# A decoder step with expert gathers: modulations between the conv's taps, first sums on GpSimd, x loaded ahead, samples normed once, v before u in each chunk

## What was changed

Modulations 4 to 7 are taken by VectorE between the taps of the first convolution, 8 and 9 behind them; TensorE makes 4 and 5 ahead of the keys. Modulations 10 and 11, and the weight tiles for them, come behind all query groups of the head, and VectorE takes them in slots 2 and 3. The pooling sums of blocks 0 and 1 are made by GpSimd. The loads of x for blocks 2 and 3 are issued earlier in SyncE's queue. The norm of the sample tokens runs on 32 rows rather than on four copies of them, its modulation comes in 16 transfers rather than 64, and the copies are made when h2 is loaded back. In each chunk GpSimd issues the v rows ahead of the u rows. Some steps in the slots stand elsewhere (the layer norm has five stages, the transposed numbers are read later).

```diff
 TILES = [("ada", n, h) for n in range(4) for h in range(2)] + HEAD + [("ada", n, h) for n in range(4, 10) for h in range(2)]
-TILES += [t for t in TAIL if t[0] == "out" or t[2] == 0] + [("ada", n, h) for n in (10, 11) for h in range(2)]
-TILES += [t for t in TAIL if t[0] == "q" and t[2]]
+TILES += TAIL + [("ada", n, h) for n in (10, 11) for h in range(2)]
 FIRST = len(TILES)
...
         out += [("top", *x, 0)] + [("exp", *w) for w in was] + [("top", *x, 1), ("top", *x, 2)] + [("nrm", *w) for w in was]
-        out += [("turn", w[1]) for w in was if w[0] == PARTS - 1] + [("top", *x, i) for i in range(3, PIECES)]
-    return out + [("gap", 1), ("exp", *todo[-1]), ("gap", 1), ("nrm", *todo[-1]), ("turn", todo[-1][1])]
+        last = [w[1] for w in was if w[0] == PARTS - 1]
+        out += [("turn", b) for b in last] + [("top", *x, i) for i in range(3, PIECES)] + [("turned", b) for b in last]
+    b = todo[-1][1]
+    return out + [("gap", 1), ("exp", *todo[-1]), ("turn", b), ("gap", 1), ("nrm", *todo[-1]), ("gap", 1), ("turned", b)]
...
     out += [("pool", g, c) for c in range(G)]
-    out += [("mean", g), ("gap", 2), ("var", g), ("gap", 1), ("silu", g), ("gap", 1)]
+    out += [("mean", g), ("gap", 1), ("centre", g), ("gap", 1), ("square", g), ("gap", 1), ("var", g), ("gap", 1), ("silu", g), ("gap", 1)]
     for n, bl in enumerate(PASSES[g]):
...
         if SB in bl:
-            out += [("gap", 4), ("norm", SB), ("gap", 2), ("turn2", SB)]
+            out += [("gap", 3), ("norm", SB), ("gap", 2), ("turn2", SB)]
     return out
...
-            return h2[:, b] if b < 2 else xr_at("x1", b) if b < NB else xr_at("fold", SB)
+            return h2[:, b] if b < 2 else xr_at("x1", b)[0:rows(b)]
...
             XUSE += ([("state", 0), ("state", 1)] if SB in bs else []) + [("x", b) for b in bs] + [("x1", b) for b in bs]
-            XUSE += [("fold", SB)] if SB in bs else []
         XNO = {use: i for i, use in enumerate(XUSE)}
-        XDMAS = [1 if use[0] != "fold" else 4 for use in XUSE]
...
                         transfers[s_ + 2].append(("mod2",))
-                elif kind == "turn2" and step[1] < NB:
+                elif kind == "turn2" and step[1] < LAST:
                     transfers[s_ + 1].append(("xr", XNO["x1", step[1]] + 2))
...
                         sp.dma_start(xr[0:NS * PS, i % 2, 0:GW], state_pool[0].rearrange("b s n -> (b s) n")).then_inc(xr_in[i % 2], 16)
-                elif use == "fold":
-                    sp.wait_ge(x1_stored[SB % 2], 16 * (SB // 2 + 1))
-                    for q in range(4):
-                        sp.dma_start(xr[q * S:(q + 1) * S, i % 2], x1_dram[T:NT, :]).then_inc(xr_in[i % 2], 16)
                 else:
...
                     sp.wait_ge(h2_stored[b % 2], 16 * (b // 2 - 1))
-                sp.dma_start(h2_dram[b], norm_tile(b)).then_inc(h2_stored[b % 2], 16)
+                sp.dma_start(h2_dram[b, 0:rows(b)], norm_tile(b)).then_inc(h2_stored[b % 2], 16)
...
                 sp.wait_ge(u_free, P * (p - 1))
-                sp.dma_start(h2[:, p % 2], h2_dram[p]).then_inc(h2_in, 16)
+                for q in range(P // rows(p)):
+                    n = rows(p)
+                    sp.dma_start(h2[q * n:(q + 1) * n, p % 2], h2_dram[p, 0:n]).then_inc(h2_in, 16)
...
                 sp.wait_ge(h2_ready, NB)
-                for q in range(4):
-                    for r in range(NS):
-                        p0 = q * S + r * TS
-                        for a, n in ((S2, 3), (A2, 4)):
-                            mod_row(sp, mod2[p0:p0 + TS, a], n, 1 + r, TS, mod2s_in)
+                for r in range(NS):
+                    for a, n in ((S2, 3), (A2, 4)):
+                        mod_row(sp, mod2[r * TS:(r + 1) * TS, a], n, 1 + r, TS, mod2s_in)
...
                 elif i == TILE_NO["q", 0, 2, 1]:
-                    for n in (10, 11):
-                        sp.wait_ge(mod_taken, n + 1)
-                        sp.dma_start(mod_dram[n], modst[:, n % 2]).then_inc(mod_last, 16)
                     x1_store(0)
                     x1_store(1)
-            spill(PARTS - 1, 1)
+                    xr_load(4)
+                    xr_load(5)
+            for part in range(2):
+                scores_load(part, 1)
+            for n in (10, 11):
+                sp.wait_ge(mod_taken, n + 1)
+                sp.dma_start(mod_dram[n], modst[:, n % 2]).then_inc(mod_last, 16)
             sp.wait_ge(mod_last, 16 * 2)
             mod_row(sp, mod2[:, GT2], 5, 0, P, gt2_in)
-            xr_load(4)
-            xr_load(5)
             y_load(0)
-            for part in range(2):
-                scores_load(part, 1)
             sp.dma_start(pool_sample[0, :, 0:PS - TS, :], state_pool[0, :, TS:PS, :]).then_inc(st_stored, 16)
...
+            def first_boxes():
...
+                pool.wait_ge(hp_ready, G)
+                a, b, z, n = box_a, box_b, zp, BX + prompt_cols(0)
+                pool.tensor_tensor(a[:, :, 0:n], z[:, :, 1:n + 1], z[:, :, 0:n], ALU.add)
+                pool.drain()
+                pool.tensor_tensor(b[:, :, 2:n], a[:, 1:4, 2:n], a[:, 1:4, 0:n - 2], ALU.add)
+                pool.drain()
+                pool.tensor_tensor(a[:, 2:4, 6:n], b[:, 1:3, 6:n], b[:, 1:3, 2:n - 4], ALU.add)
+                pool.drain()
+                pool.tensor_tensor(b[:, 2:3, 14:n], a[:, 3:4, 14:n], a[:, 3:4, 6:n - 8], ALU.add)
...
+                pool.drain()
+                for w, k in ((box_a, 0), (box_b, 1)):
+                    m = w[:, 0:3:2, BX:BX + 16]
+                    last = pool.tensor_tensor(m, m, inv[:, k:k + 3:2, :], ALU.mult)
+                last.then_inc(box_ready, 1)
...
             pool.dma_start(bout, b_out).then_inc(bout0_in, 16)
+            first_boxes()
             for n in range(4, 10):
...
                     for j in range(CH):
+                        if p:
+                            v_fetch(p - 1, c * CH + j)
+                    for j in range(CH):
                         if p < NB or c < NSG:
                             u_fetch(p, c * CH + j)
-                    for j in range(CH):
-                        if p:
-                            v_fetch(p - 1, c * CH + j)
                     if p == 0 and c == NCH // 2:
...
                     last = dve.tensor_tensor(b[:, 2:3, ..., 14:n], a[:, 3:4, ..., 14:n], a[:, 3:4, ..., 6:n - 8], ALU.add)
-                if g == 0:
...
-                    dve.drain()
-                    for w, k in ((box_a, 0), (box_b, 1)):
-                        m = w[:, 0:3:2, BX:BX + 16]
-                        last = dve.tensor_tensor(m, m, inv[:, k:k + 3:2, :], ALU.mult)
                 last.then_inc(box_ready, 1)
...
                         dve.drain()
+                    if j in (16, 26):
+                        n = 4 + (j - 16) // 5
+                        modulation(n)
+                        modulation(n + 1)
                 last.then_inc(conv_taken, c1 - c0)
...
                 dve.drain()
-                if b < NB:
-                    dve.tensor_tensor_reduce(scratch[:, :], x, x, 1.0, 0.0, ALU.mult, ALU.add, nst[:, b % 2, 0:1]).then_inc(ss_done, 1)
-                    dve.drain()
+                dve.tensor_tensor_reduce(scratch[0:n, :], x, x, 1.0, 0.0, ALU.mult, ALU.add, nst[0:n, b % 2, 0:1]).then_inc(ss_done, 1)
+                dve.drain()
             def norm(b):
-                x, h = xr_at("x1", b) if b < NB else xr_at("fold", SB), norm_tile(b)
-                if b == SB:
-                    xr_wait(dve, "fold", SB)
-                    dve.tensor_tensor_reduce(scratch[:, :], x, x, 1.0, 0.0, ALU.mult, ALU.add, nst[:, b % 2, 0:1]).then_inc(ss_done, 1)
+                n = rows(b)
+                x, h = xr_at("x1", b)[0:n], norm_tile(b)
                 if b < NB:
...
                 else:
-                    dve.wait_ge(mod2s_in, 16 * 4 * NS * 2)
-                if 2 <= b < NB:
+                    dve.wait_ge(mod2s_in, 16 * NS * 2)
+                if b >= 2:
                     dve.wait_ge(x1_stored[b % 2], 16 * (b // 2 + 1))
                 dve.wait_ge(std_done, b + 1)
-                r = nst[:, b % 2, 2:3]
-                dve.reciprocal(r, nst[:, b % 2, 1:2])
-                dve.drain()
-                dve.scalar_tensor_tensor(out=h, in0=x, scalar=r, in1=mod2[:, A2], op0=ALU.mult, op1=ALU.mult)
-                dve.drain()
-                dve.tensor_tensor(h, h, mod2[:, S2], ALU.add).then_inc(h2_ready, 1)
+                r = nst[0:n, b % 2, 2:3]
+                dve.reciprocal(r, nst[0:n, b % 2, 1:2])
+                dve.drain()
+                dve.scalar_tensor_tensor(out=h, in0=x, scalar=r, in1=mod2[0:n, A2], op0=ALU.mult, op1=ALU.mult)
+                dve.drain()
+                dve.tensor_tensor(h, h, mod2[0:n, S2], ALU.add).then_inc(h2_ready, 1)
                 dve.drain()
...
             taps(PE_CONV, G)
-            boxes(0)
             dve.wait_ge(g2_in, 16 * 4)
-            for n in range(4, 10):
+            for n in (8, 9):
```

(32 more changed lines are left out.)

## The computation

```python
def decoder_layer(x, c, ...):
    sh1, sc1, gt1, sh2, sc2, gt2 = jnp.split(silu(c) @ w_ada + b_ada, 6)
    h1 = rmsnorm(x, g_norm1) * (1 + sc1) + sh1
    proj = h1 @ w_in + b_in
    hp, cv, cg = split(proj)
    d = windowed_mean(hp, (2, 4, 8, 16)) - hp
    pool_out = einsum(d, w_pool) * pool_scale
    conv = depthwise_conv31(cv * sigmoid(cg)) + conv_b
    mix = concat(pool_out, silu(layernorm(conv))) @ w_out + b_out
    x = x + gt1 * mix
    h2 = rmsnorm(x, g_norm2) * (1 + sc2) + sh2
    s = einsum(h2 @ w_query, sub_keys)
    eid, gate = product_key_top16(s)
    a = einsum('phkd,pd->phk', u_table[eid], h2)
    out = einsum('phk,phkd->pd', gelu(a) * gate, v_table[eid])
    return x + gt2 * out
```

## The kernel as it stood

| what | value |
|---|---|
| time, median of 3 runs | 3430.72 us (3424.7 to 3434.24) |
| profiled execution, own time | 3427.47 us |
| its span | 3425.7 us |
| mean granted TensorE clock | 0.818 |
| moved by DMA | 1253.56 MB, mean 366 GB/s |

### Its profile

The page is one execution under the profiler, slowest core; times in us unless marked ns, Lnnn a source line. Parts: engine busy times, 40 slices in busy tenths (PEclk is TensorE's granted clock), DMA queues, the critical chain, the costliest instruction groups (busy, mean ns, idle before and its releaser), DMA issues.

```text
span 3425.7 us, 30468 instructions
## 1 busy us (share of the span) xinstructions
PE 2175.0 (63%) x9719; PEld 961.9 (28%) x9719; DVE 2138.4 (62%) x4866; ACT 361.6 (11%) x755; POOL 2281.3 (67%) x2223
## 2 busy tenths in 40 slices
PE   7583895668747899757437777455444444455576
PEld 6463552135412345212114444111111111111111
DVE  2456878675676677676656666666766767776301
ACT  2101241000110122100000001100000000000000
POOL 0024656677667777777757777777777777777675
PEclk9796997789968999878778989776667666776799
DMA  7767868999999999999979999999999999999998
GB/s 241 194 234 267 304 209 296 397 401 405 407 348 409 407 404 384 382 399 401 375 283 407 408 401 382 394 406 405 389 390 405 405 394 402 407 397 380 384 402 332
DMA packets 374638, 1253.56 MB, mean 366 GB/s; under 512 B 38087, under 2 KB 43103, under 8 KB 374463
## 3 DMA queue, kind: packets, MB, share of 16 engines
q0 software_dynamic: 304784, 1109.40, 83.8%
q1 hardware_dynamic: 47519, 98.17, 8.2%
q10 hardware_dynamic: 22176, 44.04, 3.4%
HBM read 1230.01 MB, written 22.06 MB: 365 GB/s over the span
## 4 chain that ended last, share of the span: by engine, by line
POOL 29%; DMA 28%; PE 23%; issue 10%; DVE 5%; SPq 3%; ACT 1%; DVEq 1%; POOLq 0%; ACTq 0%
DMA v_ring<-in_v_table_dram,eidt 22%; POOL u_ring L773 15%; POOL v_ring L790 13%; PE bank L1693 11%; PE bank L1529 3%; SPq L518 2%; PE bank L1611 2%; PE bank L1587 2%; DMA u_ring<-in_u_table_dram,eid 2%; DVE u_ring L1331 2%; PE bank L1512 1%; DMA xr<-in_x_prompt_dram 1%; POOL u_ring L790 1%; DMA u_ring<-in_v_table_dram,eidt 1%; DVE mixt L1178 1%
## 5 line engine op out<-in xcount | busy, mean ns | idle before, releaser
L1693 PE MATMUL bank<-v_ring,act_x 128*32 128x512 f32 x3984 | 1165.9, 808 | 961.7 <-DMA v_ring<-in_v_table_dram,eidt 952.1
L1331 DVE CUSTOM_DVE_ANT_0 u_ring<-u_ring,h 128x1024 f32<-128x1024 f32 x1056 | 1282.7, 1226 | 782.9 <-DMA u_ring<-in_u_table_dram,eid 688.4
L773 POOL DMA_INDIRECT u_ring<-in_u_table_dram,eid x1024 | 1143.9, 1117 | 519.4 <-issue 301.7
L790 POOL DMA_INDIRECT v_ring<-in_v_table_dram,eidt x996 | 1033.0, 1037 | 423.6 <-issue 235.1
L1693 PEld LDWEIGHTS bank<-v_ring,act_x 128*32 128x32 f32 x3984 | 269.4, 135 | 1780.2 <-issue 1764.8
L1611 PE MATMUL bank<-hbuf,wring 128*128 128x128 f32 (+1 forms) x2048 | 243.2, 279 | 4.0 <-DMA wring<-in_w_query_dram 4.0
L1611 PEld LDWEIGHTS bank<-hbuf,wring 128*128 128x128 f32 x2048 | 235.7, 194 | 33.0 <-issue 28.7
L1529 PE MATMUL bank<-zc,dring 128*128 128x384 f32 x496 | 189.4, 508 | 8.2 <-ACT dring L820 8.2
L1512 PE MATMUL bank<-hbuf,wring 128*128 128x384 f32 (+2 forms) x512 | 165.0, 481 | 14.1 <-ACT hbuf L833 10.6
L1587 PE MATMUL bank<-wring,mixt 128*128 128x512 f32 (+1 forms) x256 | 126.9, 648 | 0.0
L1354 DVE TENSOR_TENSOR scratch<-bank,mod 128x512 f32<-128x512 f32 x18 | 11.6, 686 | 175.6 <-PE bank L1693 174.3
(11 more groups left out here) (223 smaller groups left out, 1621.2 us busy)
## 6 DMA issues: line engine op xcount, KB each, us to landing
u_ring<-in_u_table_dram,eid POOLq DMA_INDIRECT x1024, 7.7
wring<-in_w_out_dram ACTq DMA_DIRECT2D x16, 1024.0 KB, 12.3
wring<-in_w_query_dram ACTq DMA_DIRECT2D x16, 1024.0 KB, 11.8
v_ring<-in_v_table_dram,eidt POOLq DMA_INDIRECT x996, 7.9
v_ring<-in_w_ada_dram SPq DMA_DIRECT2D x11, 1024.0 KB, 7.5
wring<-in_w_ada_dram SPq DMA_DIRECT2D x10, 1024.0 KB, 7.8
wring<-in_w_in_dram ACTq DMA_DIRECT2D x10, 1024.0 KB, 11.5
xr<-in_x_prompt_dram SPq DMA_DIRECT2D x16, 512.0 KB, 8.1
```

Of the source, the lines that this page charges most:

```text
L773: pool.indirect_dma_start(u_ring[:, n % NU], None, u_table[0], bass.IndirectOffsetOnAxis(ap=col, axis=0)).then_inc(u_in[n % NU], 16)
L790: pool.indirect_dma_start(place, None, v_table[0], bass.IndirectOffsetOnAxis(ap=eidt[:, b % RING, t:t + 1], axis=0)).then_inc(landed, 16)
L1331: dve.tensor_tensor_reduce(u_ring[:, n % NU], u_ring[:, n % NU], h2[:, b % 2], 1.0, 0.0, ALU.mult, ALU.add, dot[:, b % 2, k:k + 1]).then_i ...
L1693: last = pe.matmul(acc[h][j * S:(j + 1) * S, :], act_x[:, i % 2, j, a:a + S], v_place(n)[0][:, h * HALF:(h + 1) * HALF], start=(c == 0), s ...
```

## Expected

Up to about 565 us the chain through the mixer and first block's numbers was taken to bound the kernel, then full DMA engines. 3431 - 9 (head) - 17 (samples) + 40 (gather order) = 3445 us, range 3390 to 3475.

## Timing with the edit

The kernel now needs 2.0% more time.

The changed kernel took 3500.42 us (median of 8 runs, 3493.42 to 3510.03) against 3431.95 us for the kernel before, measured beside it: a ratio of 1.0202, 95% interval 1.0185 to 1.0219. It is 2% slower, above the forecast range.

What follows compares the result with a forecast made beforehand.

Steps and rivals of the forecast that it cites:

- The order of the gathers: At eight block starts, v rows first leaves about 7 us of GpSimd's time open; 5 us lost each, 40 in all.
- The price of a wait: At each of eight block boundaries, about 7 us of open GpSimd wait was counted as 5 us of lost time.
- The head: After the taps, modulations between them let weight tiles 8 and 9 be asked for sooner; 8 to 10 us gained, sums' 4 included.
- x loaded ahead: VectorE's 20 us wait for x goes, but modulations 10 and 11 come some 20 us after VectorE is there; nothing counted.
- The samples: Sample modulation in 64 pieces blocks SyncE's queue and the next block's h2; 25 us of DMA hole, 17 us saved.
- The strongest way to the other side: The ring's backlog covers the boundaries and timely x shortens the first block by 10 us: near 3395 us; faster by over 0.3%: 0.37.

## Afterwards

### Why the prediction was wrong

**The order of the gathers.** The prediction said that v rows first would leave about 7 us of GpSimd's time open at each of eight pass starts and cost 5 us each, 40 us in all. It costs 92 us: with u rows put first again and all else changed the kernel took 3408.8 us instead of 3500.4. This is the main cause of the measured outcome, and the direction and the mechanism at the pass starts were right: the order alone, put into the kernel before, gave 3505.1 us against 3432.8. The size of this term failed, for two reasons.

First, the length of the chain was read at the last pass start, the one where it is shortest. There VectorE forms the weights right behind the product of the chunk's last u row (before: the product ended at 3157.9 us, the weights began at 3158.0). At six of the other seven pass starts steps of the search for a later block's experts stand in between, 3 to 5 us of VectorE; at 2876.5 to 2881.5 us of the changed kernel they took 5 us. (At the fourth start nothing stands in between, but the product of the last u row ended 10 us after its issue, where at the last start it took 6.6.) So the way from the issue of the last u row to the v row that needs a free place was 18.7 us there (16.2 to 20.6 us at the other starts but the last), where 11 had been counted, and GpSimd stood 12.7 to 16.6 us at seven boundaries. At the eighth it stood 7.8 us, about what had been forecast. The trace of the kernel before has the same 18.7 us at its seventh pass start (2805.5 to 2824.2 us), covered by ten issues but for 5.1 us, so the length could have been read there. In windows of 10 us the DMA rate fell from 408 to 236 and 70 GB/s. That this chain holds the boundary was shown by taking it away: with VectorE's weights and the emptying of the accumulators moved ahead of the first chunk, and v rows still first, the kernel took 3448.8 us, 52 less. With the weights alone moved it took 3484.8 us, since TensorE then stood 15.7 us for the accumulators (read at the seventh start); at the first start, where there are none to empty yet, GpSimd's wait fell from 15.3 to 6.3 us.

Second, the prediction looked at the pass starts only. Inside a pass, too, TensorE's in-order queue has steps that wait for VectorE's work behind a chunk. Such a step waits longer when the u rows of that chunk are issued last, and the v rows behind it keep their places, so that GpSimd cannot issue u rows either. One, the transposes of the states, held TensorE 14.7 us in the changed kernel and 1.7 us with u rows first; a second, the transpose of found expert numbers, held it 13.5 and 1.9 us. Both lie in the fifth pass, where the order costs 27.5 us, against 8 to 13 us in the other passes of the loop; as an estimate, some 17 of the 92 us are these steps. That they are the cause there is read from the traces and was not tried by itself. The two kernels that change the order inside a pass can't give the share: with u rows first only in the first two chunks of each pass the time was 3457.8 us, and with v rows first in those two alone 3517.4 us, but each makes eight gathers for a ring of six follow each other where the order switches, which adds waits of its own.

The price of a wait was nearly right. The prediction counted 5 us of time for 7 us of wait, 0.7. In the six passes of the loop without a long inner wait, the waits at their starts were 74 us longer with v rows first than with u rows first, and the passes 63 us longer: 0.85.

**The head, forecast at 9 us of gain.** In the changed kernel's profiled execution none came. Its last modulation of the head was taken at 147.6 us against 144.9 before, and the first gather was issued at 232.2 against 230.9. The prediction saw that the tiles still had to come, but not what they would share the engines with. The chain of waits of the changed kernel:

```profile
105.04 11.97 DMA wring<-in_w_ada_dram
117.05 1.98 PE bank L1477 x32
119.05 26.48 DMA wring<-in_w_ada_dram
145.57 1.94 PE bank L1477 x32
```

and its windows there:

```profile
125.00:132.00 7.00, 4.41 (x76) 3.47 (x80) 0.58 (x2) 0.00 (x0) 1.23 (x2) 0.50 1.05 395
132.00:140.00 8.00, 1.39 (x28) 0.94 (x20) 0.00 (x0) 0.00 (x0) 0.22 (x1) 0.50 1.08 105
```

The last tile took 26.5 us, where before it took 18.5 us. GpSimd had issued the spread of a modulation's row over 128 partitions at 128.2 us, and it fell into the tiles' load; between 132 and 140 us the DMA engines were full and moved 105 GB/s. That the row load delays the tile is read from the order in the trace and was not tried by itself.

The gain isn't out of reach: six kernels were profiled that share this head, and in five of them the tile took 24.8 to 27.3 us and the first gather was issued at 232.2 to 232.8 us; in the sixth (u rows first in two chunks of a pass) the row load was issued 2 us later, at 130.4 us, the tile took 9.8 us, and the first gather was issued at 220.1 us, 11 us earlier than before the change. So the head can take two courses, and five of the six profiled executions took the one without a gain.

The Trainium skill (DMA: Bandwidth & Descriptors, Rules for kernel authors) says that DMAs issued from SyncE, ScalarE and GpSimd run on the same 16 engines and interleave; the trace agrees, with the tile issued by SyncE at about 119 us landing only at 145.6 us.

The sums on GpSimd took 2.02, 1.62, 1.07 and 0.73 us beside the taps and were off the path, so VectorE's 4 us were saved, and given back in the wait for the tiles (VectorE stood 16.2 us ahead of that modulation).

**x loaded ahead, counted as nothing.** Right, and mainly for the reason given, that modulations 10 and 11, now taken in slots 2 and 3, come late: VectorE no longer stood 20.3 us for x, but 13.3 us for modulation 10 and then 12.7 us for a u row, and took x at 323.2 us against 317.4.

**The samples, counted as 17 us of gain.** Right in kind, too small. With u rows first the pass at whose start the hole lay took 364.8 us against 389.4 before, 25 us less; the DMA moved 359 and 390 GB/s where it had moved 306 and 239, and VectorE's 23.8 us wait for h2 was gone. The whole change with u rows first gained 24 us. The samples' part was not tried by itself.

**The sum.** 3431 - 9 - 17 + 40 gave 3445; with the measured sizes it is 3432 - 24 + 92 = 3500, which comes out by construction, as both sizes are taken from the same run. That the gains of 9 and 17, together 26, come so near to the measured 24 is luck: the head gave nothing and the samples more. The term that failed is the 40. The strongest way to the other side, that the ring's places cover the boundaries, did not happen: six places leave two issues behind the first chunk's u rows, some 2.5 us, and the way back took 18.7 us.

### What to carry to other kernels

Where one in-order queue feeds two rings and the second consumer hangs on the first one's data at the start of each block, count the issues between the last row that the chain needs and the first that needs a free place, and hold them against the longest such chain, with the consumer's other steps in it, not against the one that happens to be clean. A wait length read at one boundary should be read at a second one in the middle of the loop before it is multiplied. When an edit takes one of two gates off a chain, the time may hardly move; the row that shows who released the stalled engine names the next gate.

### What the runs showed of the hardware that was not expected

Full DMA engines do not mean a full rate: in the head's window of 132 to 140 us the share was 1.08 at 105 GB/s (91 to 117 GB/s in five of the six profiles of this head), while the gathers of 4 KB rows moved 408 GB/s at 1.03. The same head can take two courses 12 us apart: in one of those six profiles the first gather was issued at 220.1 us, in the others at 232.2 to 232.8 us. GpSimd made the first sum, 128 x 1080 elements, in 2.02 us, where VectorE had taken 1.27 us in the kernel before.
